# One-core transformer layer: modulation weights loaded 1024 columns wide, early normalised input built in one run, tables on another DMA queue

### What does this kernel compute?

```python
m = jax.nn.silu(cond) @ w_mod + b_mod              # w_mod: 1024 x 6144, two conditions
h = rms_norm(x, norm1_g) * (1 + mod[:, 1]) + mod[:, 0]
u = h @ w_in
q, k, v, uf, uc, ug = jnp.split(u, cuts, axis=-1)  # uf: Fourier branch, uc: convolution branch
...
h2 = rms_norm(x, norm2_g) * (1 + mod[:, 4]) + mod[:, 3]
```

### What does the change do?

- A `w_mod` slot holds 256 rows by 1024 columns instead of 1024 rows by 256 columns. Four slots accumulate one of the six vectors in PSUM; there is one `mod_row` and one `mod_turn` for each vector (6 instead of 24). The turn uses `ident` with four column groups, and `fold` is gone.
- The first eight slots are all `w_mod`, then `uf`. All eight tiles of `h` are scaled in one run after them, the even ones on VectorE, the odd ones on ScalarE.
- The loads of the Fourier tables and of the cached keys and values move from ScalarE's queue to SyncE's, behind the first `uc`, second `uc` and first `k` slot.
- VectorE copies `v` out before it makes the low half of the chunk four ahead. Cached keys are turned one chunk later (`ckt`).

```diff
-MOD_FIRST = (0, 4, 1, 5, 2, 6, 3, 7)
-SLOTS = [("mod", j) for j in MOD_FIRST[:6]] + [("uf", 0)] + [("mod", j) for j in MOD_FIRST[6:]]
+N_VEC, VEC_SLOTS = 6, 4
+MOD_EARLY = 2 * VEC_SLOTS
+SLOTS = [("mod", j) for j in range(MOD_EARLY)] + [("uf", 0)]
...
     if _i == 0:
-        WINDOW += [("glu", 1), ("ckt", 0)]
+        WINDOW += [("glu", 1)]
     elif _i < 10:
+        WINDOW += [("ckt", 0)] if _i == 1 else []
...
             if kind == "mod":
-                return [(full, w_mod_v[:, :, 256 * j:256 * j + 256])]
+                v, i = j // VEC_SLOTS, j % VEC_SLOTS
+                return [(raw[:, r, :].rearrange("p (k c) -> p k c", k=2), w_mod_v[:, 2 * i:2 * i + 2, D * v:D * v + D])]
...
+                if (kind, j) == ("uc", 0):
+                    sp.wait_ge(xn_out, KT)
+                    for a in range(2):
+                        sp.dma_start(lat_w[:, a, :], dft_lat[P * a:P * a + P, :]).then_inc(dft_in, 16)
+                    sp.dma_start(ctx_w[:], dft_ctx).then_inc(dft_in, 16)
+                    sp.dma_start(feat_w[:].rearrange("p a c -> p (a c)"), dft_feat).then_inc(dft_in, 16)
+                if (kind, j) == ("uc", 1):
+                    sp.dma_start(ck_tok[:], cache_k[0, 0].rearrange("h n d -> n h d")).then_inc(ck_in, 16)
+                if (kind, j) == ("k", 0):
+                    sp.dma_start(cv_tok[:], cache_v[0, 0].rearrange("h n d -> n h d")).then_inc(cv_in, 16)
...
+            mod_row(0)
+            mod_row(1)
+            for k in range(0, KT, 2):
+                act_h32(k + 1)
+                high_h(k)
+                if k % 4 == 0:
+                    split_to(k // 4 + 1)
+                high_h(k + 1)
...
+            dve.wait_ge(mod_turned, 1)
+            mod_finish(0, KT, 2, 0)
+            dve.wait_ge(xn_out, KT)
+            dve.wait_ge(mod_turned, 2)
+            mod_finish(KT, KT, 3, 0)
+            norm_scale(scale1[:], KT, KT, V_N1)
+            dve.tensor_copy(stats[:, 1, 7:8], eps_t[:]).then_inc(scale_ready, 1)
+            for k in range(0, KT, 2):
+                for a, b, which in SEG:
+                    ins = dve.tensor_scalar(h32[:, k, a:b], h32[:, k, a:b], scale1[:, k, which:which + 1],
+                                            modT[:, k, which:which + 1], ALU.mult, ALU.add)
+                ins.then_inc(h32_ready, 1)
+                if k >= 2:
+                    low_h(k - 1)
+                low_h(k)
+                if k % 4 == 0:
+                    split_to(k // 4 + 1)
...
                     kind, j, part = CHUNKS[n]
-                    split_to(n + 4)
                     if kind == "v" and part == 1:
                         dve.wait_ge(chunk_done, n + 1)
                         dve.tensor_copy(v_tok[:, :, 256 * j:256 * j + 256], ps[:, 0:3, 0:256]).then_inc(v_ready, 1)
+                    split_to(n + 4)
...
                 out = mod_out(v)
-                for k in range(KT):
-                    q = slice(32 * (k % 4), 32 * (k % 4) + 32)
-                    ins = pe.matmul(out[q], condp[:, k, :], raw[:, s % RING, 256 * k:256 * k + 256], start=k < 4, stop=k >= 4)
+                for k in range(2):
+                    for q in range(4):
+                        ins = pe.matmul(out[32 * q:32 * q + 32], condp[:, 2 * i + k, :],
+                                        raw[:, s % RING, D * k + 256 * q:D * k + 256 * q + 256],
+                                        start=i == 0 and k == 0, stop=i == VEC_SLOTS - 1 and k == 1)
...
-            mod_turn(5)
+            mod_turn(1)
             pe.wait_ge(xn_out, KT)
             pe.wait_ge(x_ready, KT)
             wait_lo(pe, 0)
-            token_chunk(0, 4, range(2))
-            mod_slot(6)
-            token_chunk(0, 4, range(2, 4)).then_inc(chunk_done, 1)
-            mod_turn(6)
-            mod_slot(7)
+            token_chunk(0, 4).then_inc(chunk_done, 1)
             wait_lo(pe, 1)
-            token_chunk(1, 4, range(1))
-            mod_turn(7)
-            token_chunk(1, 4, range(1, 4)).then_inc(chunk_done, 1)
+            token_chunk(1, 4).then_inc(chunk_done, 1)
...
                 elif what == "mod":
-                    if n > MOD_LATER[0]:
-                        mod_turn(n - 1)
+                    if n > MOD_EARLY and n % VEC_SLOTS == 0:
+                        mod_turn(n // VEC_SLOTS - 1)
                     mod_slot(n)
```

More of the change, by code:

```diff
@@ L63 @@
 SMALL = ("c_ctx", "c", "norm1_g", "norm2_g", "b_mod", "conv_b", "conv_ln_g", "conv_ln_b")
-MOD_FIRST = (0, 4, 1, 5, 2, 6, 3, 7)
-MOD_LATER = range(8, 24)
-MOD_ORDER = list(MOD_FIRST) + list(MOD_LATER)
-SLOTS = [("mod", j) for j in MOD_FIRST[:6]] + [("uf", 0)] + [("mod", j) for j in MOD_FIRST[6:]]
+N_VEC, VEC_SLOTS = 6, 4
+MOD_EARLY = 2 * VEC_SLOTS
+SLOTS = [("mod", j) for j in range(MOD_EARLY)] + [("uf", 0)]
 SLOTS += [("uc", 0), ("mod", 8), ("uc", 1), ("mod", 9), ("mod", 10)]
@@ L231, in build @@
         condp = R.tile("condp", [P, KT, 32])
-        fold = R.tile("fold", [P, 2])
         raw_g = Region(R.at, 4 * SLOT).tile("raw_g", [P, SLOT])
@@ L381, in build @@
                              "xn_out"))
-        mod_done, modrow_ready, mod_turned, mod_read = (
-            sem(n) for n in ("mod_done", "modrow_ready", "mod_turned", "mod_read"))
+        mod_done, modrow_ready, mod_turned, scale_ready = (
+            sem(n) for n in ("mod_done", "modrow_ready", "mod_turned", "scale_ready"))
         h32_ready, h_hi_ready, h_ready = sem("h32_ready"), sem("h_hi_ready"), sem("h_ready")
@@ L507, in cut_chunk, with mod_out, mod_turn_out @@
             return t[:, b, :]
[L509 to L520, removed]
+        def mod_out(v):
+            return ps[:, v if v < 2 else 7, 0:256]
+        def mod_turn_out(v):
+            if v < 2:
+                return ps[:, 2 + v, 16 * v:16 * v + 16]
+            return ps[:, 7, 256 + 16 * v:256 + 16 * v + 16]
         def act_split(act, i):
@@ L577, in _ @@
                     if before == "mod":
-                        sp.wait_ge(mod_done, MOD_ORDER.index(of) + 1)
+                        sp.wait_ge(mod_done, of + 1)
                     else:
@@ L693, in square, with mod_row, act_h32, high_h @@
                 act.activation(sq[:, n % 2, :], src, ACT.Square).then_inc(sq_ready, 1)
[L695 to L705, removed]
+            def mod_row(v):
+                act.wait_ge(mod_done, VEC_SLOTS * (v + 1))
+                if v >= 2:
+                    act.wait_ge(mod_turned, v - 1)
+                act.activation(modrow[:, v % 2, :], mod_out(v), ACT.Copy).then_inc(modrow_ready, 1)
+            def act_h32(k):
+                act.wait_ge(scale_ready, 1)
+                for a, b, which in SEG:
+                    ins = act.activation(h32[:, k, a:b], h32[:, k, a:b], ACT.Identity, scale=scale1[:, k, which:which + 1],
+                                         bias=modT[:, k, which:which + 1])
+                link(ins)
+            def high_h(k):
+                if k % 2 == 0:
+                    act.wait_ge(h32_ready, k // 2 + 1)
+                act.activation(h_hi[:, k, :], h32[:, k, :], ACT.Copy).then_inc(h_hi_ready, 1)
             act.wait_ge(consts_ready, 4)
@@ L795, in _ @@
                         act.activation(kT[:, 2 * j + part, :], ps[:, part, 0:N], ACT.Copy).then_inc(k_ready, 1)
-                elif what == "mod":
-                    mod_row(n)
+                elif what == "mod" and n % VEC_SLOTS == VEC_SLOTS - 1:
+                    mod_row(n // VEC_SLOTS)
                 elif what == "ln":
@@ L1043, in _ @@
                 .then_inc(cond_ready, 1)
-            dve.tensor_reduce(fold[:], ident[:].rearrange("p (q c) -> p c q", q=4)[:, 0:2, :], axis=AX, op=ALU.add)\
-                .then_inc(cond_ready, 1)
             dve.wait_ge(std_ready, 1)
@@ L1065, in norm_scale, with low_h @@
                                               op0=ALU.add, op1=ALU.mult))
[L1067 to L1085, removed]
+            def low_h(k):
+                dve.wait_ge(h_hi_ready, k + 1)
+                dve.tensor_tensor(h_lo[:, k, :], h32[:, k, :], h_hi[:, k, :].bitcast(F32), ALU.subtract).then_inc(h_ready, 1)
+            dve.wait_ge(mod_turned, 1)
[6 more added lines that the diff above has]
+            for k in range(0, KT, 2):
+                for a, b, which in SEG:
+                    ins = dve.tensor_scalar(h32[:, k, a:b], h32[:, k, a:b], scale1[:, k, which:which + 1],
[6 more added lines that the diff above has]
+                    split_to(k // 4 + 1)
+            low_h(KT - 1)
             split_to(4)
@@ L1202, in _ @@
                 elif what == "modend":
-                    dve.wait_ge(mod_turned, 24)
+                    dve.wait_ge(mod_turned, N_VEC)
                     mod_finish(16, 32, 7, 256)
                     norm_scale(scale2[:], 32, KT, V_N2)
-                    dve.tensor_copy(stats[:, 1, 7:8], eps_t[:]).then_inc(mod_read, 1)
+                    dve.tensor_copy(stats[:, 1, 7:8], eps_t[:]).then_inc(scale_ready, 1)
                 elif what == "glu":
```

(49 more changed lines are left out.)

### Where does the old version spend its time?

The page is one execution under the profiler, slowest core; times in us unless marked ns, Lnnn a source line. Parts: engine busy times, 40 slices in busy tenths (PEclk is TensorE's granted clock), DMA queues, the critical chain, the costliest instruction groups (busy, mean ns, idle before and its releaser), DMA issues.

```text
span 657.4 us, 9417 instructions
## 1 busy us (share of the span) xinstructions
PE 615.4 (94%) x3570; PEld 437.1 (66%) x3570; DVE 322.9 (49%) x690; ACT 214.3 (33%) x418; POOL 22.6 (3%) x37
## 2 busy tenths in 40 slices
PE   2888989979999999999999999999999999999983
PEld 1666778968999999989998864444434534444342
DVE  1643246994876576545574552333332342324126
ACT  4522242321655454433442421212122302221122
POOL 1000005000000000000011200000000000000000
PEclk9977999998999999999999989999999999999997
DMA  8997759984603800917025847969999999999802
GB/s 297 339 320 248 239 192 335 289 267 137 205 1 87 217 28 5 315 58 254 13 103 193 342 162 266 374 217 404 410 410 379 409 410 409 399 408 409 336 2 96
DMA packets 103390, 164.09 MB, mean 250 GB/s; under 512 B 10404, under 2 KB 75320, under 8 KB 103352
## 3 DMA queue, kind: packets, MB, share of 16 engines
q1 hardware_dynamic: 98408, 161.18, 68.9%
q10 hardware_dynamic: 4944, 2.39, 1.4%
HBM read 161.46 MB, written 2.10 MB: 249 GB/s over the span
## 4 chain that ended last, share of the span: by engine, by line
PE 85%; DMA 5%; DVE 4%; SPq 3%; issue 1%; ACT 1%; ACTq 0%; DVEq 0%
PE ps L2036 18%; PE ps L1558 13%; PE ps L1559 12%; PE ps L1560 12%; PE ps L2061 9%; DMA raw<-w_in 3%; PE ps L1595 3%; SPq L582 2%; DMA feat_w<-dft_feat 2%; PE ps L2018 1%; PE ps L2008 1%; PE ps L2009 1%; PE ps L1968 1%; PE ps L1911 1%; PE ps L2019 1%
## 5 line engine op out<-in xcount | busy, mean ns | idle before, releaser
L1558 PE MATMUL ps<-h_hi,w_hi 128*128 128x384 f32 x288 | 100.9, 350 | 0.3 <-DVE w_lo L539 0.3
L1559 PE MATMUL ps<-h_lo,w_hi 128*128 128x384 f32 x288 | 97.1, 337 | 0.0
L1560 PE MATMUL ps<-h_hi,w_lo 128*128 128x384 f32 x288 | 97.0, 337 | 0.0
L539 DVE TENSOR_TENSOR w_lo<-raw,w_hi 128x1024 fp32r<-128x1024 f32 (+1 forms) x66 | 71.2, 1091 | 33.0 <-ACT w_hi L529 32.3
L2036 PE MATMUL ps<-raw,xp 128*64 128x512 f32 x320 | 73.9, 599 | 0.0
L529 ACT ACTIVATE w_hi<-raw 128x1024 fp32r<-128x1024 f32 (+1 forms) x66 | 61.5, 947 | 19.6 <-DMA raw<-w_in 18.3
L1558 PEld LDWEIGHTS ps<-h_hi,w_hi 128*128 128x128 f32 x288 | 54.5, 189 | 6.8 <-issue 4.8
L1559 PEld LDWEIGHTS ps<-h_lo,w_hi 128*128 128x128 f32 x288 | 54.5, 189 | 0.9 <-issue 0.8
L1560 PEld LDWEIGHTS ps<-h_hi,w_lo 128*128 128x128 f32 x288 | 54.4, 189 | 0.0
L2036 PEld LDWEIGHTS ps<-raw,xp 128*64 128x64 f32 x320 | 20.9, 136 | 37.8 <-issue 37.8
L1448 DVE SCALAR_TENSOR_TENSOR xT<-ps,modT,xT 128x128 f32<-128x128 f32 x80 | 27.9, 411 | 22.1 <-PE ps L2019 22.0
(11 more groups left out here) (360 smaller groups left out, 1133.3 us busy)
## 6 DMA issues: line engine op xcount, KB each, us to landing
raw<-w SPq DMA_DIRECT2D x80, 512.0 KB, 7.6
raw<-w_mod SPq DMA_DIRECT2D x24, 1024.0 KB, 8.7
raw_m<-w SPq DMA_DIRECT2D x16, 1024.0 KB, 8.9
raw<-w_in SPq DMA_DIRECT2D x28, 512.0 KB, 6.8
raw_o<-w SPq DMA_DIRECT2D x16, 512.0 KB, 11.3
raw<-w SPq DMA_DIRECT2D x8, 1024.0 KB, 15.2
raw<-w_in SPq DMA_DIRECT2D x7, 1024.0 KB, 9.4
raw<-w_out SPq DMA_DIRECT2D x4, 1024.0 KB, 6.1
```

Of the source, the lines that this page charges most:

```text
L539: eng.tensor_tensor(cut_chunk(w_lo, kind, i % SPLIT), raw_chunk(kind, s % RING, part), cut_chunk(w_hi, kind, i % SPLIT).bitcast(F32), ALU. ...
L1558: pe.matmul(out, a_hi, b_hi, start=start, stop=False)
L1559: pe.matmul(out, a_hi, b_lo, start=False, stop=False)
L1560: return pe.matmul(out, a_lo, b_hi, start=False, stop=stop)
```

### What were the times without the change?

| what | before |
|---|---|
| time, median of 3 | 657.07 us |
| the profiled execution: its own time, its span | 661.06 us, 657.4 us |
| PE busy, share of span | 615.4 us, 94% |
| DVE busy | 322.9 us, 49% |
| ACT busy | 214.3 us, 33% |
| moved by DMA | 164.09 MB, mean 250 GB/s |
| 24 loads of w_mod | 1024 KB each, 8.7 us from issue to landing (median) |
| PE busy, 0 to 13, 13 to 24, 24 to 34, 34 to 44, 44 to 58 us | 0.74, 10.46, 6.99, 9.78, 9.64 us |
| DVE busy, 110 to 130 us | 19.78 us |

### Did it help?

The edit saved 1.5% of the run time.

| what | before | after |
|---|---|---|
| time, median | 656.77 us (4 runs, 655.19 to 659.09) | 647.38 us (4 runs, 644.33 to 648.88) |
| ratio | | 0.985, 95% interval 0.9825 to 0.9875 |
| profiled execution: its own time, its span | 661.06 us, 657.4 us | 648.18 us, 646.4 us |
| PE busy | 615.4 us | 607.9 us |
| loads of w_mod, issue to landing (median) | 8.7 us | 7.2 us |

The change saves 9.4 us. 641 us was predicted, with a range of 634 to 649 us: the time lies in it, near its upper end, but only 9.4 of the 16 us came. The interval of the ratio is clear of 1, yet 1.5% is less than the 2% from which a change is called faster; the prediction had given 0.93 to faster and 0.04 to the same.

A forecast was written before the change was run, and what follows sets the result against it. DMA was taken to bound the kernel until about 57 us, then TensorE with VectorE close behind. Savings of 8.5 us at the start and 4, 1.5 and 2 us in the window sum to 16: 657 - 16 = 641 us, range 634 to 649.

The forecast's parts named there:

- The rate of the wide loads: Early stage: wide modulation loads move 400 GB/s; eight take 21 us instead of 25, the eighth landing at about 28 us.
- The run over h and the two Fourier chunks: After the eighth load: turn and scale 3 us, scaling eight tiles some 10 us, then two Fourier chunks ending near 43 us.
- The tables: Fourier tables, loaded behind the first uc slot, should land before 40 us, ahead of the Fourier matmul that waited for one.
- The start as a whole: Up to the Fourier matmul: it starts at 48 to 50 us instead of 57.49 us, 8.5 us saved.
- The removed turns, 4 us: Window: twelve of sixteen turns, at 0.34 us each, leave TensorE's chain and save 4 us.
- The gate and the copy of v, 1.5 and 2 us: Window: cached keys no longer wait for the gate, 1.5 us; v's copy no longer stands behind a low half, 2 us.
- "The expert stage only moves forward.": Expert stage: it only starts earlier; no gain or loss of its own was put in the sum.
- the window: Stretch from the first Fourier matmul to the first attention product: savings of 4, 1.5 and 2 us were claimed.
- The rival: Start: loads under 330 GB/s, TensorE at half clock, no gain there, VectorE behind in the window; 662 us; chance of slower 0.03.

### Why the saving came, and why it was 9 us and not 16

The change makes the kernel 9.4 us faster (656.77 to 647.38 us), mainly because modulation weights in rows of 4 KB instead of 1 KB load faster. The early stage waits for them: the rate between 13 and 24 us rose from 348 to 414 GB/s, and with rows of 1 KB put back alone it was 348 GB/s again and the kernel took 652.81 us. That is 5.4 of the 9.4 us. The Trainium skill, "DMA: Bandwidth & Descriptors", under "Why small descriptors are slow (HBM only)", gives a fixed cost of about three cycles per packet beside one cycle for 32 bytes. By that cost alone an estimate for 4 KB over 1 KB rows is 35/32 against 131/128, 7% more. The measured rate rose by 19%. The direction agrees, the size doesn't, and the measurement decides.

The time lies in the predicted range, but not every step of the sum held. Point by point:

- **The rate of the wide loads.** Predicted 400 GB/s and the eighth slot at 28 us. Measured 414 GB/s, and TensorE starts on that slot at 29.8 us. The rate was right; the slot came 1.8 us late (the first 13 us moved 308 GB/s).
- **The run over h and the two Fourier chunks.** Predicted to end near 43 us; they ended at 47.0 us. This step failed by 4 us, in three parts. The scaling began at 32.6 us instead of 31, since the eighth slot was late. The last low half (the rest that VectorE computes) ended at 44.0 us, 11.4 us on instead of 10. And TensorE was done 3.0 us behind it instead of 2. TensorE's first chunk started only at 36.7 us: ScalarE made the high half (its fp32r copy) of the weights at 34.2 us, behind its own scaling and copying of h, and VectorE the low half at 35.3 us. TensorE stood idle for 4.74 us, with a clock of 0.68 from 34 to 44 us.
- **The tables.** Predicted to land before 40 us; the last landed at 38.0 us. What the prediction did not price is the clock: TensorE no longer comes out of a wait of 2.65 us into 6 us at half clock. The first six Fourier matmuls took 4.60 us and now take 2.15 us. The move to SyncE's queue as such gave nothing: with the tables put back on ScalarE's queue alone the kernel took 647.7 us. They had been late because the last early modulation row was; it came at 43.8 us and now comes at 31 us.
- **The start as a whole.** Predicted 8.5 us; the first Fourier matmul starts 6.05 us earlier in the profiled execution. With rows of 1 KB put back 1.8 us of them were left, so 4.2 us are the length of the rows and 1.8 us the new order.
- **The removed turns, 4 us.** This step, that twelve turns leave TensorE's chain and each gives back its time, failed for at least half of them. A chain that runs through TensorE did not mean that TensorE's work set the pace. Six of the twelve lay between modulation slots 13 and 19. With twice their work put back there, 4 us, the kernel took 645.5 us, no more than the 647.4 us without it. From about 97 us to the copy of v VectorE works without a gap (20.00 of 20 us between 110 and 130 us), and TensorE, when faster, waits 3.26 us at its end. The other six, three ahead of 86 us and three behind the copy of v, come to 2 us at 0.34 us each; whether they paid is not shown.
- **The gate and the copy of v, 1.5 and 2 us.** With both orders undone, the cached keys turned right behind the gate of the convolution branch and a low half made ahead of the copy of v, that copy came 3.1 us later, counted from the first Fourier matmul. At the first attention product 2.1 us of that were left. The kernel took 650.57 us, 3.2 us more, but the intervals overlap. Predicted 3.5 us: near in sum, split otherwise. In the trace 2.5 us are the gate, at the low half that needs the delayed load.
- **"The expert stage only moves forward."** It took for granted that what was won ahead reaches the experts whole. This failed: from the first attention product to the experts the lead shrank by 1.7 us. Removing a 32-byte tile moved h and the tiles behind it by 32 bytes. A matmul that reads 384 columns from them now starts every 178.3 instead of 176.0 ns on average. With an unused 32-byte tile in its place this stretch takes 169.44 us, as before (169.45 us), against 171.14 us. The prediction, from rows of the kernel before, had no such term.

The sum in the traces is 6.05 us at the start, 8.1 us in the window (to the first attention product) and minus 1.7 us from the addresses: 12.5 us. That the window came near its 7.5 us is luck. Six turns of it gave nothing, while 2.5 us came from the Fourier matmuls that left the half clock and at least 1.3 us from faster loads (with rows of 1 KB put back this window took 132.3 us, against 131.0 us in the changed kernel and 129.8 to 130.4 us in three others with rows of 4 KB and the same orders), and neither was in the sum.

Behind the routing the traces lose another 1.7 us: the last down projection took 5.28 us in the changed kernel's trace and 3.58 us in the six others, so that the lead at the end is 10.9 us. The remaining 1.5 us lie between two single traces and the medians; the executions of the changed kernel alone differ by 4.6 us (644.33 to 648.88). TensorE's clock differs between executions too. Of the seven traces (before, after, five experiments), three kept the full clock through the routing, between 355 and 400 us, and took 31.2 us from the mark at 353.55 us of the changed kernel to the first long run of 24 expert matmuls; three, before and after among them, took 33.6 us and one 34.4 us, at a mean clock of 0.92. What decides it in a given execution stays open.

The rival was slower loads with TensorE at half clock through the Fourier chunks and the first chunks of the convolution branch, 662 us in all. With rows of 1 KB the first half of it came, 348 GB/s and a clock of 0.50 from 34 to 44 us, but from 44 to 58 us the clock was 0.98, and the kernel stayed below the one before (652.81 us, ratio 0.9924).

### What carries over to other kernels?

Where a stage waits for weights, lay the loads out so that each row is long, even if that changes which part of the result comes first; here it was worth 5 us for 24 MB. Before pricing work that is taken off an engine, look for the idle time in front of the next wait: an engine that waits 3 us at the end of a stretch gives nothing back for work removed ahead of it. When a tile is removed or added, check the addresses behind it, and the start-to-start time of one unchanged loop in both traces.

### What was unexpected in the hardware?

A shift of 32 bytes in SBUF changes the pace of TensorE. Groups of matmuls on h between 150 and 345 us; columns: line, engine, operation, tiles, shape, count, busy us, mean ns of one. First the changed kernel, then the one with the 32 bytes put back:

```profile
L1565 PE MATMUL ps<-h_hi,w_hi 128*128 128x384 f32 x192 | 66.4, 346 | 0.3 <-DVE w_lo L536 0.3
L1567 PE MATMUL ps<-h_hi,w_lo 128*128 128x384 f32 x192 | 64.9, 338 | 0.0
```

```profile
L1566 PE MATMUL ps<-h_hi,w_hi 128*128 128x384 f32 x192 | 66.0, 344 | 0.3 <-DVE w_lo L537 0.3
L1568 PE MATMUL ps<-h_hi,w_lo 128*128 128x384 f32 x192 | 64.5, 336 | 0.0
```

The mean of one is 2 ns longer at the shifted addresses, and 2.3 to 2.5 ns from start to start, in the traces of all five kernels with those addresses, and in neither of the two at the old ones. Which of the shifted tiles matters, and whether it is the offset within 64 bytes, wasn't tried.

The loads from HBM reached 434 GB/s in single stretches of half a microsecond of the changed kernel's early stage, and 379 to 421 GB/s in the ten busiest slices of the expert stage.

VectorE's convolution taps change their pace within one kernel. In the changed kernel seven taps took 8.27 us from 99.23 us on, while GpSimd ran its four masks over the bias (92.81 to 104.35 us), and 3.90 us each time later. In the kernel before, five taps took 7.18 us from 111.36 us on, beside masks that ran until 116.50 us, and 2.80 us ahead of them. No run moved the masks, so the cause is not shown. The taps alone lose some 4 us there, in the stretch that VectorE paces.
